# Eleven first places for expert weights, output weights in places chunk by chunk, and a gather parted behind two pieces

## The edit

The first eleven pieces get places of their own. One of them is the room of `memhat` and `memT`; for that the gate's gelu moves to `memT`, the expert's small tiles move to `xT` and the arena, and the silu is overwritten in place. The order of the places changes, and with it what each first load waits for. The output weights' four chunks and their high parts lie in places that are freed chunk by chunk. The last norm's gain is loaded by SyncE's queue once the recurrence's gates are done, not by ScalarE's queue earlier. The buffer `b_` of the recurrence lies in `xs`, so one wait in VectorE goes. The first expert's gather is run for four of eight column blocks ahead of piece 0 (five before) and for four behind it, and its first copy takes two blocks (four before); piece 1 waits for the second copy (piece 2 before).

```diff
-WIDES = 10
+WIDES = 11
...
-            w = (1, 2, None, 8, 7, 4, 6, 3, 0, 5)[b]
-            if w is None:
+            w = (1, 2, "x", 7, 8, 4, "mem", 0, 3, 6, 5)[b]
+            if w == "x":
                 return keep[:, 2 * KD * T:4 * KD * T]
+            if w == "mem":
+                return keep[:, 4 * KD * T:6 * KD * T]
...
-                home = [("squares", 0), ("arena", 4096), ("ring", 0), ("ring", 1)][WOUT2.index(key[1])]
+                home = [("ring", FFN_SLOTS + 3), ("ring", 1), ("ring", FFN_SLOTS + 1), ("arena", 6144)][WOUT2.index(key[1])]
+                last_at[home] = slot_no[("win2", (1, 1, 3, 3)[WOUT2.index(key[1])])]
...
+            if key == ("wout2", WOUT2[1]):
+                return slot(0)
+            if key == ("wout2", WOUT2[3]):
+                return view(4096, SLOT)
...
-        gel = v3(10272, CT, T)
+        gel = memT[:, CT:KD, :]
...
+        normf = view(E0 + 648, D)
+        xe = v3(E0 + 648 + D, KD, CAP)
...
             sp.wait_ge(dn_used, NFFN * NCH)
+            sp.wait_ge(tile_done, done("li13"))
+            sp.dma_start(normf, A["normf_g_2"].partition_broadcast(P)).then_inc(normf_loaded, 16)
             for i in range(12):
                 if i in (0, 1):
                     sp.wait_ge(tile_done, done(f"fo{2 * i + 1}"))
                 if i == 3:
+                    sp.wait_ge(tile_done, done("fa31"))
+                    sp.wait_ge(l_ic, 2)
+                if i == 4:
                     sp.wait_ge(tile_done, done("fb3"))
-                if i == 4:
-                    sp.wait_ge(lru_full, 2)
-                if i in (5, 7):
-                    sp.wait_ge(wout_used, CAT + (2, 4)[(i - 5) // 2])
+                if i == 6:
+                    sp.wait_ge(lru_out, 2)
+                if i in (5, 7, 8, 9):
+                    sp.wait_ge(wout_used, CAT + (1, None, 2, 3, 4)[i - 5])
                 if i >= WIDES:
                     sp.wait_ge(moe_used, i - WIDES + 1)
                 expert_load(0, i, i)
...
-            return (memT, memhat)[dr][:, 0:CT, :], i_[:, CT:KD, :], (mixH, mixT)[dr][:, 0:CT, :], (v3(8208, CT, T), conv)[dr]
+            return (memT, memhat)[dr][:, 0:CT, :], i_[:, CT:KD, :], (mixH, mixT)[dr][:, 0:CT, :], xs[:, CT * dr:CT * (dr + 1), :]
...
-                        b = bank(2) if first and k >= KD // 2 else bank(1)
+                        b = bank(2) if first and k >= 2 else bank(1)
...
                     if i == 1 and q is None:
-                        gather(0, range(KD // 2 + 1, KD), first=True)
-                    if i == 2 and q is None:
+                        gather(0, range(4, KD), first=True)
                         pe.wait_ge(xe_ready, 1)
...
-            gather(0, range(KD // 2 + 1), first=True)
+            gather(0, range(4), first=True)
...
-            act.dma_start(normf, A["normf_g_2"].partition_broadcast(P)).then_inc(normf_loaded, 16)
...
+            act.wait_ge(tile_done, done("fo3"))
             split_mix(("wout2", WOUT2[3]))
...
-                if dr:
-                    dve.wait_ge(l_ic, 2)
```

More of the change, by code:

```diff
@@ L150, in place @@
             return ctx.enter_context(nc.sbuf_tensor(name, [P, n], F32)), at
-        ARENA = 18304
+        ARENA = 18328
         bulk, bulk_at = place("bulk", 10 * SLOT + ARENA)
@@ L690, in program @@
         lw = view(16252, 16 * P).rearrange("p (m c n) -> p m c n", m=4, c=CT)
-        esilu, ehid, ehT = [flat(memhat)[:, i * HALF:(i + 1) * HALF] for i in range(3)]
-        xe = flat(memhat)[:, 3 * HALF:3 * HALF + KD * CAP].rearrange("p (k s) -> p k s", k=KD)
+        ehid, ehT = [flat(xT)[:, i * HALF:(i + 1) * HALF] for i in (2, 3)]
+        esilu = ehid
         eout = flat(xT)[:, 0:2 * HALF].rearrange("p (h n) -> p h n", h=2)
@@ L700, in program @@
         pe_T = v3(E0 + 392, TT, P)
[L701 to L704, removed]
+        work = view(E0 + 136, T)
+        parts = view(E0 + 136, T)
+        mask = v3(E0 + 520, TT, NE)
+        tri = view(E0 + 392, P)
+        normf = view(E0 + 648, D)
+        xe = v3(E0 + 648 + D, KD, CAP)
         rw = cst[:, C_BLK:C_BLK + 2 * P].rearrange("p (k e) -> p k e", k=KD)
         sel, mean_part = cst[:, C_SEL:C_SEL + NE + 1], cst[:, C_PART:C_PART + CAP]
-        normf = flat(memT)[:, D:2 * D]
         gain2 = small[:, 240:240 + KD]
@@ L1562, in gather @@
                     for t in range(TT):
-                        b = bank(2) if first and k >= KD // 2 else bank(1)
+                        b = bank(2) if first and k >= 2 else bank(1)
                         ins = pe.matmul(b[:, T + k * CAP:T + (k + 1) * CAP], xn[:, t, k * P:(k + 1) * P], S1[:, t, :],
-                                        start=(t == 0 and k in (0, KD // 2 if first else 0)), stop=(t == TT - 1),
+                                        start=(t == 0 and k in (0, 2 if first else 0)), stop=(t == TT - 1),
                                         skip_group_check=True)
-                    if first and k == KD // 2 - 1:
+                    if first and k == 1:
                         ins.then_inc(gx_half, 1)
@@ L2791, in _ @@
             dve.wait_ge(gx_half, 1)
-            dve.tensor_tensor(xe[:, 0:KD // 2, :], bank(1)[:, T:T + T // 2].rearrange("p (k s) -> p k s", s=CAP),
-                              gain2[:, 0:KD // 2].unsqueeze(2).broadcast_to([P, KD // 2, CAP]), ALU.mult).then_inc(xe_half, 1)
+            dve.tensor_tensor(xe[:, 0:2, :], bank(1)[:, T:T + 2 * CAP].rearrange("p (k s) -> p k s", s=CAP),
+                              gain2[:, 0:2].unsqueeze(2).broadcast_to([P, 2, CAP]), ALU.mult).then_inc(xe_half, 1)
             dve.wait_ge(gx_done, 1)
-            dve.tensor_tensor(xe[:, KD // 2:KD, :], bank(2)[:, T + T // 2:2 * T].rearrange("p (k s) -> p k s", s=CAP),
-                              gain2[:, KD // 2:KD].unsqueeze(2).broadcast_to([P, KD // 2, CAP]),
+            dve.tensor_tensor(xe[:, 2:KD, :], bank(2)[:, T + 2 * CAP:2 * T].rearrange("p (k s) -> p k s", s=CAP),
+                              gain2[:, 2:KD].unsqueeze(2).broadcast_to([P, KD - 2, CAP]),
                               ALU.mult).then_inc(xe_ready, 1)
```

## The computation

```python
# x: 256 rows of 1024
h = rmsnorm(x, norm1_g) @ w_in                    # lx, lg (recurrent part, gate), fo (Fourier part)
# rglru forward and backward, times gelu(gate); fft2(...).real over the Fourier part
x = x + concat(lru, fourier) @ w_out              # w_out 1024 x 1024
h = rmsnorm(x, norm2_g)
aff = softmax(h @ w_router); gate, idx = top_k(aff.T, 32)      # each of 16 experts picks 32 rows
xin = h[idx]
eo = (silu(xin @ w_gate[e]) * (xin @ w_up[e])) @ w_down[e]     # 1024 x 2048, 1024 x 2048, 2048 x 1024, float32
x = x.at[idx].add(gate * eo); out = rmsnorm(x, normf_g)
```

## Where the time went without the edit

| | before |
|---|---|
| median of three runs | 2116.19 us |
| profiled execution, its own time | 2116.44 us |
| its span in the trace | 2114.6 us |
| TensorE busy / VectorE / ScalarE | 1848.2 / 802.9 / 598.9 us |
| DMA rate in the slices after the 23rd | 427 to 429 GB/s |
| share of the chain of waits: TensorE / DMA | 58% / 38% |
| issue to landing of a 2 MB piece issued at 1153.3 / 1208.8 / 1212.1 / 1215.7 us | 7.1 / 8.1 / 10.2 / 11.5 us |

### Profiler output for the unedited kernel

The page is one execution under the profiler, slowest core; times in us unless marked ns, Lnnn a source line. Parts: engine busy times, 40 slices in busy tenths (PEclk is TensorE's granted clock), DMA queues, the critical chain, the costliest instruction groups (busy, mean ns, idle before and its releaser), DMA issues.

```text
span 2114.6 us, 30799 instructions
## 1 busy us (share of the span) xinstructions
PE 1848.2 (87%) x13330; PEld 1367.2 (65%) x13330; DVE 802.9 (38%) x940; ACT 598.9 (28%) x705; POOL 133.2 (6%) x140
## 2 busy tenths in 40 slices
PE   8999999999999999999999986786667667677766
PEld 8999997999999997699999831222223212122221
DVE  6556556655756564766568400000000000000000
ACT  5334546443433355643347300000000000000001
POOL 4100011400000000220002000000000000000000
PEclk9999999999999999999999987788887878778788
DMA  7555452555655554065566999999999999999998
GB/s 256 190 183 166 157 192 97 170 179 179 200 169 194 194 168 141 21 209 180 179 213 211 380 429 428 427 428 428 428 429 428 429 428 428 429 428 429 428 429 344
DMA packets 182536, 603.95 MB, mean 286 GB/s; under 512 B 11952, under 2 KB 139440, under 8 KB 158016
## 3 DMA queue, kind: packets, MB, share of 16 engines
q1 hardware_dynamic: 180416, 600.90, 73.5%
q10 hardware_dynamic: 1792, 1.49, 0.2%
q0 software_dynamic: 256, 0.52, 0.1%
HBM read 601.84 MB, written 1.05 MB: 285 GB/s over the span
## 4 chain that ended last, share of the span: by engine, by line
PE 58%; DMA 38%; DVE 2%; ACT 1%; issue 0%; SPq 0%; ACTq 0%; POOL 0%; DVEq 0%; POOLq 0%
DMA bulk<-in_w_up 21%; PE ps L1032 21%; PE ps L1046 11%; DMA bulk<-in_w_down 8%; DMA bulk<-in_w_gate 8%; PE ps L1209 3%; PE ps L1606 3%; PE ps L1632 2%; PE ps L1103 2%; PE ps L1104 2%; PE ps L1102 2%; PE ps L998 2%; PE ps L1112 1%; DMA bulk<-in_ffn_w_up 1%; PE ps L1114 1%; PE ps L1113 1%
## 5 line engine op out<-in xcount | busy, mean ns | idle before, releaser
L1032 PE MATMUL ps<-part,part 128*128 128x256 f32 x3840 | 460.6, 280 | 1.1 <-DVE part L2200 1.0
L1032 PEld LDWEIGHTS ps<-part,part 128*128 128x128 f32 x3840 | 455.9, 188 | 1.7 <-DVE part L2200 1.5
L1606 PE MATMUL ps<-bulk,keep 128*32 128x512 f32 x1792 | 274.0, 744 | 165.3 <-DMA bulk<-in_w_up 113.0
L2200 DVE TENSOR_TENSOR part<-bulk,part 128x2048 fp32r<-128x2048 f32 x88 | 202.9, 2347 | 255.5 <-ACT part L1698 255.5
L1606 PEld LDWEIGHTS ps<-bulk,keep 128*32 128x32 f32 x1792 | 56.6, 124 | 376.2 <-DMA bulk<-in_w_up 153.4
L1046 PE MATMUL ps<-part,part 128*128 128x256 f32 x2112 | 255.3, 279 | 0.0
L1046 PEld LDWEIGHTS ps<-part,part 128*128 128x128 f32 x2112 | 251.6, 188 | 0.0
L1698 ACT ACTIVATE part<-bulk 128x2048 fp32r<-128x2048 f32 x86 | 160.3, 1912 | 257.8 <-DMA bulk<-in_ffn_w_up 236.2
L2775 DVE TENSOR_TENSOR keep<-keep,ps 128x512 f32<-128x512 f32 x16 | 11.0, 687 | 535.6 <-PE ps L1606 535.6
L1632 PE MATMUL ps<-bulk,keep 128*32 128x512 f32 x944 | 140.7, 731 | 34.7 <-DMA bulk<-in_w_down 34.1
L2209 DVE TENSOR_TENSOR part<-bulk,part 128x2048 fp32r<-128x2048 f32 x46 | 105.3, 2306 | 46.1 <-ACT part L1713 46.0
(11 more groups left out here) (308 smaller groups left out, 2173.8 us busy)
## 6 DMA issues: line engine op xcount, KB each, us to landing
bulk<-in_w_up SPq DMA_DIRECT2D x59, 2048.0 KB, 39.7
bulk<-in_w_down SPq DMA_DIRECT2D x58, 2048.0 KB, 40.4
bulk<-in_w_gate SPq DMA_DIRECT2D x53, 2048.0 KB, 40.9
bulk<-in_ffn_w_gate SPq DMA_DIRECT2D x44, 1024.0 KB, 7.5
bulk<-in_ffn_w_up SPq DMA_DIRECT2D x44, 1024.0 KB, 10.0
bulk<-in_ffn_w_down SPq DMA_DIRECT2D x44, 1024.0 KB, 5.1
keep<-in_w_gate SPq DMA_DIRECT2D x11, 2048.0 KB, 40.6
bulk<-in_w_out SPq DMA_DIRECT2D x16, 1024.0 KB, 5.0
```

What stands on the lines that cost most here:

```text
L1032: ins = pe.matmul(y, w_, x_, start=(k == m == 0), stop=(k == KD - 1 and m == 2))
L1606: ins = pe.matmul(ps[j * CAP:(j + 1) * CAP, half, :], xe[:, k, :], w[:, kk, j * HALF:(j + 1) * HALF], start=(k == 0), stop=(k == KD - 1))
L2200: dve.tensor_tensor(hi(slot(3 * b + i)), slot(3 * b + i), as32(w_hi(f, b, i)), ALU.subtract).then_inc(gu_split, 1)
```

## Timing with the edit

Change in run time: -0.18%.

The changed kernel takes 2112.77 us (median of 20 runs, 2111.86 to 2116.0) against 2116.64 us before, run beside it: 3.87 us or 0.18% less, ratio 0.9982, 95% interval 0.9976 to 0.9989. The profiled execution has a span of 2110.5 us, 4.1 us shorter.

A forecast was written before the change was run, and what follows sets the result against it. From about 1215 us the DMA engines were taken to bound the kernel (192 pieces of 2 MB at 428 GB/s). Piece 12 landing 3.5 us sooner, taken as 3.3 us, gave 2112.9 us, range 2110.3 to 2116.4.

The forecast's parts named there:

- The sum: At piece 12: landing near 1223.7 us against 1227.2 before, 3.5 us gained, of which 3.3 us was taken for the end.
- piece 10 was put near 1210 and piece 11 near 1215: In the stream of first loads: piece 10 lands eight pieces behind piece 2, near 1210 us, piece 11 near 1215.
- piece 12 would find an empty queue: At piece 12: issued near 1216.2 us into an empty queue, it lands after 7.1 to 8 us, against 11.5 before.
- Pieces 5 to 10 have places in time: In the first loads: pieces 5 to 10 find places in time; only piece 11 waits for the expert's first matmuls.
- piece 3 some 7 us sooner: In the first loads: piece 3 needs only the fourth Fourier tile and goes some 7 us sooner than 1169.31 us.
- The norm's 0.5 MB was to fit in the idle time before piece 0: Ahead of piece 0: the norm's 0.5 MB load fits in the idle time before the first gate, which ends at 1153.
- The parted gather was to make four pieces used 0.5 us later: On TensorE: piece 0 starts about 0.5 us sooner, but four pieces are used about 0.5 us later.
- Piece 12 still waits for four pieces used.: At piece 12: its wait for four pieces used stays; issued at 1215.69 us before, it now goes near 1216.2.
- The case for slower: Output block and router: late splits of the output weights hold them back by 6 us, giving 2119 us; slower had chance 0.10.

## Looking back

### Why the prediction held, and where single steps did not

The pieces named here are the loads of expert weights, 2 MB each, counted from 0 in the order of SyncE's queue; a piece is used when TensorE has done its matmuls. Distances are from the issue of piece 0, and each comes from one traced execution.

**Main cause.** The kernel got faster because the stream of expert weights no longer runs dry around 1175 us and ahead of piece 10, while the last mixer block and the first expert run (piece 10 landed 7.0 us behind piece 9 before, 4.9 after); a gap of some 2 us ahead of piece 12 is left, and everything behind is one nearly continuous DMA stream at 428 GB/s. Piece 12 landed at 73.9 us before and at 70.0 after, the last whole piece at 946.0 and 943.0. With only the old waits ahead of pieces 3 to 11 put back, and all else as changed, piece 12 landed at 74.2, and the time was 2116.42 us against 2116.89 for the kernel before beside it: the gain was gone. TensorE started on piece 0 at 53.0 us there and in the changed kernel alike, so it is not TensorE reaching the experts sooner that won the time.

**The sum: 3.5 us at piece 12, 3.3 us at the end.** The median time fell by 3.87 us (2112.77, forecast 2112.9). Against piece 0 the gain was 3.9 us at piece 12. Counted from the start of the execution it was 5.1 us (1222.1 in place of 1227.2, forecast 1223.7), because the profiled run after was ahead by 1.2 us at piece 0 already. In the six experiments built on the changed kernel, piece 0 was issued between 1152.53 and 1153.67, and in the kernel before at 1153.26, so that 1.2 us is at least in part chance. From piece 12 on, 0.9 us of the gain was lost again: piece 15 landed 6.1 us behind piece 14 after and 5.2 before. Why is open; over the eight traces the distance from piece 12 to the last whole piece went from 871.7 to 873.0 us. The closeness of the forecast to a tenth is therefore partly luck. The terms of the sum held better: piece 10 was put near 1210 and piece 11 near 1215, and they landed at 1210.0 and 1215.0; that piece 12 would find an empty queue and land in 7.1 to 8 us in place of 11.5 was seen, with 7.2.

**"Pieces 5 to 10 have places in time"**, and piece 3 some 7 us sooner. Held: piece 3 was issued 6.9 us sooner against piece 0, and pieces 5 to 10 landed 4.8 to 5.0 us apart, with no gap. What the prediction did not say is how the two parts of the change depend on each other. With the early loads of pieces 3 to 9 kept and pieces 10 and 11 waiting as with ten places, the DMA engines moved nothing from 1206 to 1209, and the time was 2116.63 against 2116.89: next to nothing gained. With the old waits of pieces 3 to 9 and the eleventh place kept, the time was 2115.22 against 2116.89, 1.67 us gained, with an interval of the ratio (0.9984 to 1.0002) that reaches none; in its traced execution, the slowest of 11, piece 12 landed at 73.5.

**The norm's 0.5 MB was to fit in the idle time before piece 0.** It did not fit: piece 0 landed 9.0 us after its issue, and 7.1 with the norm loaded behind piece 11. No cost is seen at the end, as piece 1 was issued only 5.6 us behind piece 0 and piece 2 landed at 18.8 in place of 18.6 us; with the norm loaded later the time was 2112.95.

**The parted gather was to make four pieces used 0.5 us later**, and piece 12 with it. The times on TensorE were right: the gather ahead of piece 0 takes 0.5 us less, there are 0.45 us idle before piece 1, and piece 12 was issued at 62.8 us in place of 62.4. The loss was not seen. With the old gather put back piece 12 was issued 0.4 us sooner and still landed later, at 70.7 in place of 70.0, for in that execution the data of piece 11 held it up and not its own wait. Piece 11 waits for piece 0's matmuls, a wait that the prediction took as met in time either way; it went at 55.5 in place of 55.0 us and landed at 65.8 in place of 62.9. How much of that is the wait is open, as in two more traces the same piece, issued at 54.9 and 55.0, landed at 63.2 and 64.0. The times (2113.82 against 2116.06 before beside it, where the changed kernel had 2112.77 against 2116.64) agree that the parted gather costs nothing, but do not show that it helps.

**"Piece 12 still waits for four pieces used."** Held, and it left a new gap of some 2 us at 1214 to 1217. Letting it wait for two in place of four closed that gap and brought its landing from 70.0 to 69.0 and the time to 2112.19; this is within the runs' uncertainty of the changed kernel.

**The case for slower**, that the splits of the output weights come late and hold TensorE back by 6 us, did not come about: TensorE began the gather of the first expert's rows 51.2 us behind the issue of piece 0 before and 51.1 after.

### What to carry to other kernels

Where a long stream of loads sets the end, write down for each load when it is issued, when its predecessor's bytes end, and which wait comes last. A load held by a compute engine's progress goes at the same time however early the loads ahead of it were: if the queue is empty by then, what was won ahead of it is lost there. Here the earlier loads without the eleventh place gained 0.26 us, the eleventh place without the earlier loads 1.67, and both together 3.87. Compare traces by the distance from the first event of the stage, since the start of the stage moved by up to 1.6 us between traces here. And check where the traced execution stands among its kernel's times before taking a microsecond from it: two of the eight here were the slowest, or level with the slowest, of their kernel.

### What the hardware showed beside that

- A 2 MB load into an empty queue landed 7.1 us after its issue (piece 0 of the kernel before) or 7.2 (piece 12 of the changed kernel), and in one kernel, where nothing had moved for 3 us, 8.1; loads in a full queue land 4.9 us apart. So a restart cost 2.2 us or more. The Trainium skill, page "DMA: Bandwidth & Descriptors", section "Anatomy of one DMA — SWDGE (gpsimd) path", gives a fixed cost of about 2.0 us beside bytes over 436 GB/s, fitted for loads issued by GpSimd; the shortest of these loads of SyncE's queue come near it (7.1 - 4.9 = 2.2).
- The rate does not come back at once: in the changed kernel the first windows of 1 us after the issue of piece 12 moved 98 and 180 GB/s, then 475, with piece 13 issued by then.
- The broadcast load of 4 KB to 128 partitions (0.5 MB in the destination) took 4.2 us from issue to landing. The 2 MB load issued 2.8 us behind it landed 9.0 us after its issue in the changed kernel, and 7.1 with the broadcast moved behind piece 11.
